# Two fp32 blocks on one core: GpSimd adds squares that TensorE summed, and one operand is split earlier

## What was changed

Four `to_y` stages (w_out, ffn_out2, attn_out, gla_out): GpSimd adds the squares of units 0 to 6 into `t4[:, 0:2]`; TensorE sums that and the last unit's squares with four products at the end. Two residuals of block 2: GpSimd adds the squares of X's 16 tiles into `x_squares`, between its additions `X + t`, and TensorE sums them once, ahead of the last eighth of the first unit. The split of attn_out's operand moves from behind attn_in to behind the eighths of attn_in's last unit, as gla_out's already is. The renamed semaphores carry the same events.

```diff
+def pe_y_sums(k, turn, n):
+    pe = k.pe
+    pe.wait_ge(k["root_made"], 2 * turn + 1)
+    for j in range(4):
+        if j < 2:
+            pe.wait_ge(k["y_added"], 6 * turn + 6)
+        else:
+            pe.wait_ge(k["y_squared"], 8 * turn + 8)
+        m = pe.e.matmul(k.b(6, n), k.C("ones"), (k.t4 if j < 2 else k.sq)[:, j, 0:n], start=j == 0, stop=j == 3,
+                        skip_group_check=True)
+    m.then_inc(k["y_summed"], 1)
...
 def pe_to_y(k, u0, n, stage, turn, before=None):
...
-        if c:
-            squares(c - 1)
-    squares(7)
+    pe_y_sums(k, turn, n)
...
 def pe_feed_forward(k):
...
-        if q == 4 and c:
-            sums(c - 1)
-    sums(7)
+    pe_y_sums(k, 1, S)
...
 def pe_first_unit(k, name, stage, r, low_rank=False):
...
-        for kt in (2 * q, 2 * q + 1):
-            pe_sum(k, i0 + kt, T2, kt == 0, kt == KT - 1)
+        if q == 7:
+            pe.wait_ge(k["x_squares_added"], 15 * r + 15)
+            pe.e.matmul(k.b(6), k.C("ones"), k.x_squares[:, :], start=True, stop=True).then_inc(k["squares_summed"], 1)
         pe.wait_ge(k["operand_made"], 8 * stage + q + 1)
...
-    pe_to_y(k, k.unit["attn_out"], T2, 4, 1)
+    pe_to_y(k, k.unit["attn_out"], T2, 4, 2, "attn_in_evicted")
...
+    steps += [(185 + q, lambda q: act_high2(k, q), (q,)) for q in range(7)]
...
+def act_high2(k, q):
+    act = k.act
+    act.wait_ge(k["outs_gated"], q + 1)
+    act.wait_ge(k["eighth_multiplied"], 8 * k.unit["attn_out"] - 7 + q)
+    for kt in (2 * q, 2 * q + 1):
+        act.e.activation(k.ah[:, kt, :], k.proj2[:, kt, :], ACT.Copy).then_inc(k["operand_high"], 1)
...
 def act_attn_out(k):
-    act = k.act
-    for kt in range(KT):
-        act.wait_ge(k["outs_gated"], kt // 2 + 1)
-        act.e.activation(k.ah[:, kt, :], k.proj2[:, kt, :], ACT.Copy).then_inc(k["operand_high"], 1)
-    act_to_y(k, k.unit["attn_out"], k.y2, T2, 1)
+    act_high2(k, 7)
+    act_to_y(k, k.unit["attn_out"], k.y2, T2, 2)
...
+    steps += [(186 + q, lambda q: dve_low2(k, q), (q,)) for q in range(7)]
...
-def pool_residual(k, n, x0):
-    pool = k.pool
+def pool_residual(k, n, x0, r=None):
+    pool, acc = k.pool, k.x_squares
+    def square(kt):
+        pool.wait_ge(k["squares_made"], 32 + 16 * r + kt + 1)
+        pool.wait_ge(k["x_squares_added"], 15 * r + kt - 1) if kt >= 2 else None
+        pool.e.tensor_tensor(acc[:, :], k.sq[:, 0, :] if kt == 1 else acc[:, :], k.sq[:, kt % 4, :],
+                             ALU.add).then_inc(k["x_squares_added"], 1)
     for kt in range(KT):
         pool.wait_ge(k["term_made"], x0 + kt + 1)
         pool.e.tensor_tensor(k.X[:, kt, 0:n], k.X[:, kt, 0:n], k.t4[:, kt % 4, 0:n], ALU.add).then_inc(k["x_added"], 1)
+        if r is not None and kt >= 3:
+            square(kt - 2)
+    if r is not None:
+        square(KT - 2)
+        square(KT - 1)
+
+def pool_y_squares(k, turn, n):
+    pool, acc, of = k.pool, k.t4[:, 0:2, 0:n], lambda c: k.sq[:, 2 * (c % 2):2 * (c % 2) + 2, 0:n]
+    for c in range(1, 7):
+        pool.wait_ge(k["y_squared"], 8 * turn + c + 1)
+        pool.wait_ge(k["y_added"], 6 * turn + c - 1) if c >= 2 else None
+        pool.e.tensor_tensor(acc, of(0) if c == 1 else acc, of(c), ALU.add).then_inc(k["y_added"], 1)
...
```

More of the change, by code:

```diff
@@ L281, in memory @@
         self.kend3 = sb("kend3", [P, 2, 2, T2], at=A + 13952)
+        self.x_squares = sb("x_squares", [P, T2], at=A + 8704)
         self.sc3 = sb("sc3", [P, 2, T2], at=A + 18304)
@@ L778, in pe_feed_forward @@
     u0 = k.unit["ffn_out2"]
[L780 to L783, removed]
     for e in range(48):
@@ L892, in pe_attention2, with pe_first_unit @@
         do(*args)
-def pe_first_unit(k, name, stage, i0, low_rank=False):
+def pe_first_unit(k, name, stage, r, low_rank=False):
     pe, s0 = k.pe, 8 * k.unit[name]
@@ L958, in scores @@
             pe.wait_ge(k["vv_made"], 3 * h + 3)
-            pe.wait_ge(k["head_roots_made"], h) if h else None
+            pe.wait_ge(k["head_roots_made"], 4 + h) if h else None
         two_tiles(o(lo, n), key(k.ex, 1), fq(F_AT[c], n))
@@ L1015, in pe_program @@
     pe_feed_forward(k)
-    pe_first_unit(k, "attn_in", 3, 48)
+    pe_first_unit(k, "attn_in", 3, 0)
     pe_project(k, "attn_in", 3)
-    pe_to_y(k, k.unit["attn_out"], T2, 4, 1)
-    pe_first_unit(k, "gla_in", 5, 64, True)
+    pe_to_y(k, k.unit["attn_out"], T2, 4, 2, "attn_in_evicted")
+    pe_first_unit(k, "gla_in", 5, 1, True)
     pe_project(k, "gla_in", 5)
-    pe_to_y(k, k.unit["gla_out"], T2, 6, 2, "gla_in_evicted")
+    pe_to_y(k, k.unit["gla_out"], T2, 6, 3, "gla_in_evicted")
     pe_finish(k)
@@ L1280, in act_to_y @@
         if c >= 2:
-            act.wait_ge(k["y_summed"], 8 * turn + c - 1)
+            act.wait_ge(k["y_added"], 6 * turn + max(1, c - 2))
         act.e.activation(k.sq[:, b:b + 2, 0:n], src, ACT.Square).then_inc(k["y_squared"], 1)
     act_ahead(k)
-    act.wait_ge(k["y_summed"], 8 * turn + 8)
+    act.wait_ge(k["y_summed"], turn + 1)
 def act_residual(k, i0, x0, n, gain=None, u=None):
@@ L1291, in act_residual @@
         act.wait_ge(k["x_added"], x0 + kt + 1)
-        act_square(k, i0 + kt, k.X[:, kt, 0:n])
+        if u is None:
+            act_square(k, i0 + kt, k.X[:, kt, 0:n])
+        else:
+            if kt >= 4:
+                act.wait_ge(k["x_squares_added"], 15 * (i0 // 16 - 2) + kt - 4)
+            act.e.activation(k.sq[:, kt % 4, 0:n], k.X[:, kt, 0:n], ACT.Square).then_inc(k["squares_made"], 1)
         if gain is not None:
@@ L1297, in act_residual @@
             act_split(k, 8 * u + (kt - 5) // 2 + RING)
-    act.wait_ge(k["squares_summed"], i0 + 16)
+    act.wait_ge(k["squares_summed"], i0 + 16 if u is None else 31 + i0 // 16)
     act_root(k, k.rs2, n)
@@ L1336, in act_feed_forward @@
     act_ahead(k)
-    act.wait_ge(k["squares_summed"], 48)
+    act.wait_ge(k["y_summed"], 2)
     act_root(k, k.rs, S)
 def act_squares(k, c):
-    for i in (2 * c, 2 * c + 1):
-        k.act.wait_ge(k["third_evicted"], c + 1)
-        act_square(k, 32 + i, k.y1[:, i, 0:S])
+    act, b = k.act, 2 * (c % 2)
+    act.wait_ge(k["third_evicted"], c + 1)
+    if c >= 2:
+        act.wait_ge(k["y_added"], 6 + max(1, c - 2))
+    act.e.activation(k.sq[:, b:b + 2, 0:S], k.y1[:, 2 * c:2 * c + 2, 0:S], ACT.Square).then_inc(k["y_squared"], 1)
 def act_attn_in(k):
@@ L1386, in key_root @@
         act.e.activation(k.rsh[:, :, :], k.rsh[:, :, :], ACT.Sqrt, bias=k.col[:, 0:1],
-                         scale=1.0 / P).then_inc(k["k_root_made"], 1)
+                         scale=1.0 / P).then_inc(k["head_roots_made"], 1)
     def query_root(g):
@@ L1559, in act_program @@
     act_feed_forward(k)
-    act_residual(k, 48, 16, T2, gain(96), k.unit["attn_in"])
+    act_residual(k, 32, 16, T2, gain(96), k.unit["attn_in"])
     act_attn_in(k)
     act_attn_out(k)
-    act_residual(k, 64, 32, T2, gain(112), k.unit["gla_in"])
+    act_residual(k, 48, 32, T2, gain(112), k.unit["gla_in"])
     act_gla_in(k)
@@ L1566, in act_program @@
     act_high3(k, 7)
-    act_to_y(k, k.unit["gla_out"], k.y2, T2, 2)
+    act_to_y(k, k.unit["gla_out"], k.y2, T2, 3)
     act_finish(k)
@@ L1695, in dve_operand, with dve_low2 @@
         low(kt)
-def dve_low(k, stage, src, n):
+def dve_low2(k, q):
     dve = k.dve
[L1701 to L1705, removed]
+    dve.wait_ge(k["outs_gated"], q + 1)
+    for kt in (2 * q, 2 * q + 1):
+        dve.wait_ge(k["operand_high"], 64 + kt + 1)
+        m = dve.e.tensor_tensor(k.al[:, kt, :], k.proj2[:, kt, :], k.ah[:, kt, :].bitcast(F32), ALU.subtract)
+    m.then_inc(k["operand_made"], 1)
 def dve_w_in(k):
@@ L2061, in key_recip @@
     def key_recip(p, j):
-        dve.wait_ge(k["k_root_made"], p + 1)
+        dve.wait_ge(k["head_roots_made"], p + 1)
         k.key_recip = dve.step(dve.e.reciprocal(k.rsh[:, j, :], k.rsh[:, j, :]))
@@ L2135, in dve_up @@
     dve.wait_ge(k["low_rank_made"], 1)
-    dve.wait_ge(k["squares_summed"], 80)
+    dve.wait_ge(k["squares_summed"], 34)
     dve.e.tensor_tensor(k.lr[:, :], k.b(5, p=48), k.rs2[0:48, :], ALU.mult).then_inc(k["lr_made"], 1)
@@ L2222, in recip @@
     def recip(h):
-        dve.wait_ge(k["head_roots_made"], h + 1)
+        dve.wait_ge(k["head_roots_made"], 4 + h + 1)
         k.recip3 = dve.step(dve.e.reciprocal(proj[:, 2 * h, :], proj[:, 2 * h, :]))
@@ L2292, in dve_program @@
     dve_attn_in(k)
-    dve_low(k, 4, k.proj2, T2)
+    dve_low2(k, 7)
     dve_to_y(k, k.unit["attn_out"])
@@ L2462, in pool_program @@
     run(pool_hgrn(k))
+    pool_y_squares(k, 0, S)
     pool_residual(k, S, 0)
-    pool_residual(k, S, 16)
+    pool_y_squares(k, 1, S)
+    pool_residual(k, S, 16, 0)
     pool_attention2(k)
-    pool_residual(k, T2, 32)
-    pool.wait_ge(k["squares_made"], 80)
+    pool_y_squares(k, 2, T2)
+    pool_residual(k, T2, 32, 1)
+    pool.wait_ge(k["squares_made"], 64)
     pool.after(pool.step(pool.e.memset(k.rs[:, :], 1.0)))
@@ L2470, in pool_program @@
     pool_gla(k)
+    pool_y_squares(k, 3, T2)
     pool_residual(k, S, 48)
```

## The program it belongs to

```python
def rmsnorm_2(x, w):
    xf = x.astype(jnp.float32)
    y = xf * lax.rsqrt(jnp.mean(xf * xf, axis=-1, keepdims=True) + NORM_EPS)
    return (y * w.astype(jnp.float32)).astype(x.dtype)
# block 1
x = x + gate1 * rmsnorm(merged @ w_out, g_post_mix)            # w_out, 256 tokens
x = x + gate2 * rmsnorm((silu(g) * u) @ w_ffn_out, g_post_ffn) # ffn_out, 256 tokens
# block 2, i = 0 attention, i = 1 GLA, 272 tokens
for i in range(DEPTH_2):
    y = rmsnorm_2(h, pre_norm[i])              # sums of squares of X
    y = attention_mixer(...) if i == 0 else gla_mixer(...)  # attn_in .. attn_out, gla_in .. gla_out
    h = h + rmsnorm_2(y, post_norm[i])         # sums of squares of y
```

## Where the time went without the edit

| | before |
|---|---|
| time, median of 3 | 2659.49 us |
| profiled execution: own time, span | 2666.95 us, 2665.6 us |
| TensorE busy | 2502.3 us (94%) |
| VectorE, ScalarE, GpSimd busy | 66%, 50%, 8% |
| chain that ended last | PE 80%, DVE 9%, ACT 5%, DMA 3%, issue 2%, POOL 1% |
| mean granted TensorE clock | 0.972 |

### Profiler output for the unedited kernel

One profiled execution on the slowest core, in us unless ns is written; L12 is line 12 of the kernel. 1 busy time (PEld: TensorE's weight loads), 2 busy tenths in 40 slices (PEclk: granted clock), 3 DMA queues, 4 the chain that ended last, 5 costly groups with the idle time before them and its releaser, 6 DMA issues.

```text
span 2665.6 us, 42877 instructions
## 1 busy us (share of the span) xinstructions
PE 2502.3 (94%) x17791; PEld 2304.8 (86%) x17791; DVE 1748.7 (66%) x2828; ACT 1338.7 (50%) x2377; POOL 225.5 (8%) x243
## 2 busy tenths in 40 slices
PE   3779999999997999999999998999999999999997
PEld 2679998999996888888888887998888979899997
DVE  6868676777877776577666657665655476566554
ACT  2335646654544554455545545555564446444453
POOL 0001120100002000000000002111100020211002
PEclk7889999999998999999999999999999999999998
DMA  9966666669983886688666653433334525344452
GB/s 314 378 223 195 201 195 193 200 225 301 294 283 112 232 242 204 187 235 231 180 191 189 190 176 115 136 127 111 113 126 142 162 91 159 111 127 127 143 159 79
DMA packets 506592, 493.16 MB, mean 185 GB/s; under 512 B 15063, under 2 KB 480366, under 8 KB 506126
## 3 DMA queue, kind: packets, MB, share of 16 engines
q1 hardware_dynamic: 506398, 490.42, 59.1%
HBM read 488.28 MB, written 2.10 MB: 184 GB/s over the span
## 4 chain that ended last, share of the span: by engine, by line
PE 80%; DVE 9%; ACT 5%; DMA 3%; issue 2%; POOL 1%; SPq 0%; DVEq 0%; ACTq 0%
PE bank L469 18%; PE bank L452 15%; PE bank L454 14%; PE bank L453 14%; PE bank L471 9%; DMA araw<-in_w_ada_dram 2%; DVE acc L1608 2%; DVE wl L1578 2%; ACT wh L1034 1%; PE bank L877 1%; PE bank L978 1%; POOL X L2308 1%; PE bank L851 1%; PE bank L645 1%; PE bank L735 1%
## 5 line engine op out<-in xcount | busy, mean ns | idle before, releaser
L1578 DVE TENSOR_TENSOR wl<-wraw,wh 128x512 fp32r<-128x512 f32 x1464 | 1025.1, 705 | 844.9 <-ACT wh L1034 842.4
L1034 ACT ACTIVATE wh<-wraw 128x512 fp32r<-128x512 f32 x1464 | 918.2, 630 | 1202.0 <-PE bank L454 799.8
L452 PE MATMUL bank<-ah,wh 128*128 128x272 f32 (+1 forms) x3488 | 1037.9, 298 | 29.6 <-DVE wl L1578 13.9
L454 PE MATMUL bank<-ah,wl 128*128 128x272 f32 (+1 forms) x3488 | 1003.3, 288 | 0.0
L453 PE MATMUL bank<-al,wh 128*128 128x272 f32 (+1 forms) x3488 | 999.8, 287 | 0.0
L452 PEld LDWEIGHTS bank<-ah,wh 128*128 128x128 f32 x3488 | 665.1, 191 | 67.2 <-DVE wl L1578 24.9
L453 PEld LDWEIGHTS bank<-al,wh 128*128 128x128 f32 x3488 | 664.5, 191 | 4.1 <-issue 1.2
L454 PEld LDWEIGHTS bank<-ah,wl 128*128 128x128 f32 x3488 | 664.2, 190 | 0.0
L469 PE MATMUL bank<-pair,wh 128*128 128x512 f32 x1408 | 495.2, 396 | 9.3 <-DVE pair L1683 4.9
L471 PE MATMUL bank<-pair,wl 128*128 128x256 f32 x1408 | 395.7, 281 | 0.0
L469 PEld LDWEIGHTS bank<-pair,wh 128*128 128x128 f32 x1408 | 265.5, 189 | 71.2 <-DVE pair L1683 10.0
(11 more groups left out here) (343 smaller groups left out, 2185.0 us busy)
## 6 DMA issues: line engine op xcount, KB each, us to landing
araw<-in_w_ada_dram SPq DMA_DIRECT2D x192, 512.0 KB, 5.3
wraw<-in_w_ffn_in_dram SPq DMA_DIRECT2D x176, 512.0 KB, 5.3
wraw<-in_w_in_dram SPq DMA_DIRECT2D x74, 1024.0 KB, 6.2
wraw<-in_attn_w_in_dram SPq DMA_DIRECT2D x48, 1024.0 KB, 5.2
wraw<-in_gla_w_in_dram SPq DMA_DIRECT2D x48, 1024.0 KB, 5.4
wraw<-in_w_ffn_out_dram SPq DMA_DIRECT2D x40, 1024.0 KB, 5.4
wraw<-in_w_out_dram SPq DMA_DIRECT2D x16, 1024.0 KB, 7.4
wraw<-in_attn_w_out_dram SPq DMA_DIRECT2D x16, 1024.0 KB, 5.3
```

The costliest lines, as they stand in the source:

```text
L452: pe.e.matmul(out(j), wh, ah(kt), start=first(j, i), stop=False, skip_group_check=True)
L454: m = pe.e.matmul(out(j), wl, ah(kt), start=False, stop=last(j, i), skip_group_check=True)
L1034: act.e.activation(k.wh[:, s % RING, :], src, ACT.Copy).then_inc(k["high_made"], 1)
L1578: dve.e.tensor_tensor(k.wl[:, r, :], src, k.wh[:, r, :].bitcast(F32), ALU.subtract).then_inc(k["low_made"], 1)
```

## Forecast, written ahead of the run

The prediction took TensorE to bound the kernel, busy 94% of the span. Gains of 22.5 and 5.5 us less losses of 11.5 us made about 16.5 us, so 2643 us, between 2633 and 2655.

## Measured

The edit saved 0.68% of the run time.

The changed kernel took 2641.81 us (median of 4 runs, 2640.84 to 2646.53) against 2660.05 us before (median of 4 runs, 2658.64 to 2664.61): a ratio of 0.9932, 95% interval 0.9915 to 0.9949, or 18.2 us less. The profiled execution took 2640.84 us, with a span of 2639.5 us.

A forecast was written before the change was run, and what follows sets the result against it.

The forecast's parts named there:

- 25 pairs of sums: Four y stages: six pairs leave TensorE in each of three, seven in ffn_out2, at about 0.9 us: 22.5 us gained.
- The early split of attn_out's operand: attn_out's start: a 4.3 us wait before the first product and the slower start behind it go, about 5.5 us gained.
- The two residuals of block 2: GpSimd's additions of X's squares delay TensorE: 7.5 us lost in attn_in's first unit, about 2 us in gla_in's.
- the pace: Residual into attn_in: GpSimd needs 3.8 us for two tiles instead of 3.24, about 3.5 us lost over 12 tiles.
- The three last additions: attn_in's first unit: three square additions behind the last tile make TensorE wait about 4 us more than before.
- 2 us for a lower clock: A lower granted clock in TensorE's longer waits may cost 2 us more.
- The rival: Residuals: GpSimd's additions and VectorE's splits slow each other, 16 us lost per first unit, end 2666 us; slower by over 0.2%: 0.06.

## Review

### Why the prediction was right

Forecast were 2643 us (2633 to 2655); measured were 2641.8 us against 2660.05 us before. The main cause is TensorE's time: in four stages that TensorE bounds, 25 pairs of float32 sums left its stream, and each had cost 0.9 us. With as many pairs given back to TensorE, as products that wait for no square, the kernel took 2665.7 us, 23.9 us more than the changed one. The mechanism was right for the two gains; for the loss in the residuals it was partly wrong, and that the sum came so near is in part luck, since its errors cancel. The terms one by one:

- **25 pairs of sums at 0.9 us each, 22.5 us.** Right. By the traces w_out lost 5.5 us, ffn_out2 6.2, gla_out 5.5, and attn_out 5.5 beside the early split, together 22.7 us. That the seventh pair of a stage falls into the wait for the last unit's eviction, and so brings nothing, fits too: three stages gained the price of six pairs and ffn_out2 that of seven.
- **The early split of attn_out's operand, 5.5 us.** Right: with that part alone the kernel took 2655.1 us beside 2661.5 us before, and in the trace the stretch to attn_out's end became 5.5 us shorter. ScalarE and VectorE had the room in attn_in's last unit: the longest wait of TensorE's products around the border of the two stages is 0.4 us, where it was 4.3 us.
- **The two residuals of block 2 lose 9.5 us, 7.5 in attn_in's first unit and 2 in gla_in's.** Right in size, since with X's squares summed by TensorE again the kernel took 2632.1 us, 9.7 us less; but the parts were mis-sized. The forecast for attn_in was 3.5 us from a pace that GpSimd would set, at 3.8 us for two tiles, and 4 us from the three additions of squares behind the last tile. The pace was 4.24 us, so that from the first to the last addition of X it took 26.75 us (1602.59 to 1629.34) instead of 20.69 us (1616.59 to 1637.28): 6.1 us. GpSimd's own work was forecast well, at 3.88 us for two tiles. The step that failed was to take VectorE's durations as fixed. VectorE has no gap in this loop (busy 3.24 of 3.24 us before, 4.24 of 4.24 us after), and beside GpSimd's work, now almost without a gap too, one of its two `t` (the residual's term) went from 0.47 to 0.99 us and one of its two `al` (the operand's low part) from 0.49 to 0.99 us: this is the 1.0 us that two tiles became longer. Had they kept their lengths, GpSimd's 3.88 us would have set the pace, about as forecast (an estimate).

  The three last additions cost little, because TensorE had been late there before. From the start of the last addition of X to the last eighth of the first unit it took 3.59 us then (1637.28 to 1640.87), in which TensorE still had two pairs of its own sums and an eighth to do:

```profile
1640.87 0.49 PE L452 MATMUL bank<-ah,wh 128*128 128x272 f32 x1
```

  In the changed kernel the additions' sum and the operand of the last eighth came almost together:

```profile
1629.34 0.92 POOL L2329 TENSOR_TENSOR X<-X,t 128x256 f32<-128x256 f32 x1 [0.36 <-DVE t L1963]
1630.22 3.06 POOL L2324 TENSOR_TENSOR x_squares<-x_squares,sq 128x272 f32<-128x272 f32 x3
...
1631.66 1.93 DVE L1952 SCALAR_TENSOR_TENSOR al<-X,vec,ah 128x272 fp32r<-128x272 f32 x2
...
1633.34 0.72 PE L901 MATMUL bank<-x_squares,cs 128*128 128x272 f32 x2 [0.75 <-POOL x_squares L2324]
...
1633.70 0.49 PE L453 MATMUL bank<-ah,wh 128*128 128x272 f32 x1
```

  The additions ended at 1633.28 us, and VectorE's two `al` at 1633.59 us. From the start of the last addition of X to the last eighth it took 4.36 us (1629.34 to 1633.70): 0.8 us more instead of 4. Together that is 6.9 us for the 7.5 forecast. In gla_in the last eighth began 34.47 us after the reciprocal that opens the residual (2119.69 to 2154.16), and 31.19 us before (2137.76 to 2168.95): 3.3 us for the 2 forecast (2.9 to 4.0 us by the traces of the other kernels that leave this part as before). It is less than in attn_in because TensorE's own sums had held it up there before: with those sums and nearly all of X's additions left out, the last eighth began 27.77 us after the reciprocal.
- **2 us for a lower clock.** No such cost shows. The granted clock was 0.58 between 1623 and 1631 us, after TensorE's waits, and from 1624.45 to 1629.94 us products started 0.23 us apart, as at the lower level (1.2 GHz); but TensorE was waiting for VectorE anyway, and in the last eighth, from 1633.70 us on, products started 0.125 us apart, as at the upper level (2.4 GHz).

The terms measured are 22.7 + 5.5 - 6.9 - 3.3 = 18.0 us, and the medians differ by 18.2 us. So close an agreement is chance too: in parts whose code is the same, single executions differed by up to 3.2 us. Against the forecast, the pace cost 2.6 us more, the last additions 3.2 us less, gla_in 1.3 us more and the clock 2 us less. The rival, that GpSimd and VectorE slow each other, was the right mechanism with the wrong price: 10 us for the two residuals instead of 32. With 14 of 15 of GpSimd's additions of X's squares left out of each residual, `al` in the loop fell back to 0.49 us, two tiles to 3.23 us and the time to 2628.4 us.

The Trainium skill (GPSIMD Engine Reference, Specifications) says that GpSimd's SBUF interfaces are shared with VectorE, and that VectorE's instructions with two SBUF inputs contend with it. The traces agree: `al`, which reads two tensors, took 0.99 us instead of 0.49 us beside GpSimd's additions. How the two engines take turns no run here shows.

### What to carry to other kernels

Work that is moved off the engine that bounds the kernel has to be priced anew in each stage where it moves: the same additions of squares were free in the matmul stages (-22.7 us), where GpSimd had nothing else to do and VectorE had room, and cost 10 us in the residuals, where both stood in the loop that made the tiles. Where two engines will run side by side all the time, take the durations of both from rows in which they do, not from rows in which one of them waits: the moved work itself took what was forecast, and the loss came from the engine beside it. An undone part of a change, run by itself, is the quickest way to see a loss inside a gain: without the X part this change gave 29 us.

### What the runs showed of the hardware

- A pair of float32 sums of 256 or 272 columns costs TensorE 0.9 us in a stream of other products, though its four records start within 0.7 us: the first product behind them follows late as well.
- VectorE's subtraction for the weights' low part (128x512) took 0.68 us alone and 1.22 us beside GpSimd; GpSimd's addition of 272 columns took 0.77 us at the shortest and up to 1.23 us beside VectorE.
- GpSimd's multiplications in gla_in took 0.8 to 0.9 us each in five traces and 1.8 to 2.6 us in the profile before; what made that one execution differ stays open.
